# The order of the head pairs in an even layer's attention: two loops made one

### What does this kernel compute?

```python
def even_mixer(a_lat, a_ctx, rows, cols, w_in, q_norm, kv_norm, w_q_up, w_uk, w_uv, rel_bias, w_out, ctx_out):
...
    o_mla_lat, o_mla_ctx = mla_heads(p_lat[..., :MLA_IN], p_ctx[..., :MLA_IN], rows, cols,
                                     q_norm, kv_norm, w_q_up, w_uk, w_uv, ctx_out)
...
    o_na_lat, o_na_ctx = na_heads(na_l[:, :, 0], na_l[:, :, 1], na_l[:, :, 2],
                                  na_c[:, :, 0], na_c[:, :, 1], na_c[:, :, 2], rel_bias, ctx_out)
    o_lat = jnp.concatenate([o_mla_lat, o_na_lat], axis=-1) @ w_out
    o_ctx = jnp.concatenate([o_mla_ctx, o_na_ctx], axis=-1) @ w_out if ctx_out else None
    return o_lat, o_ctx
```

### What was edited?

The two loops over the head pairs become one: for each head pair `hp` and query block `i` the latent heads' pair is appended, and right behind it the neighbourhood heads' pair of the same block. The pairs themselves, their operands, their buffers and what they wait for stay as they are; `work(u, base)` gives the scratch buffers by the position in the list.

```diff
@@ -479,12 +479,9 @@
             for hp in range(4):
                 for i in range(4):
                     nk, qs = T if i >= 2 else CTX, slice(i * P, (i + 1) * P)
+                    bias = [(CTX, nab[:, h, (i - 2) * SEQ:(i - 1) * SEQ]) for h in (2 * hp, 2 * hp + 1)] if i >= 2 else None
                     out.append(pair(len(out), ATT2, [(qf[0:96, h, qs], kf[0:96, h, 0:nk]) for h in (2 * hp, 2 * hp + 1)],
                                     nk, heads(mv, hp), osb[:, hp, qs]))
-            for hp in range(4):
-                for i in range(4):
-                    nk, qs = T if i >= 2 else CTX, slice(i * P, (i + 1) * P)
-                    bias = [(CTX, nab[:, h, (i - 2) * SEQ:(i - 1) * SEQ]) for h in (2 * hp, 2 * hp + 1)] if i >= 2 else None
                     out.append(pair(len(out), ATT2, [(naq[r, hp, qs], nak[r, hp, 0:nk]) for r in HALF],
                                     nk, heads(nav, hp), osb[:, 4 + hp, qs], bias=bias,
                                     need=(("bias_in", 16),) if i >= 2 else ()))
```

### What did one profiled run look like?

How to read it: one execution, slowest core, us unless ns; L and a number is a source line. 1 busy time by engine, 2 the same in 40 slices (tenths; PEclk the granted TensorE clock), 3 DMA queues, 4 the chain that set the end, 5 groups by cost and what they waited for, 6 DMA issues and landing times.

```text
span 2344.7 us, 41804 instructions
## 1 busy us (share of the span) xinstructions
PE 2236.1 (95%) x17494; PEld 1546.2 (66%) x17494; DVE 1027.4 (44%) x2209; ACT 463.0 (20%) x1028; POOL 0.2 (0%) x4
## 2 busy tenths in 40 slices
PE   6999899999999999999999999989999999999998
PEld 3554356899987433333334347558888887788998
DVE  2036757544423222222223307445444643557786
ACT  3010252332312100000002116411001001341110
POOL 0000000000000000000000000000000000000000
PEclk8999999999998999999999999999999999999999
DMA  9265697100063999999992111022222223213442
GB/s 368 90 235 226 256 405 312 57 4 4 22 251 113 381 423 422 421 422 422 422 417 124 54 59 50 19 72 80 82 90 90 90 90 104 73 38 143 165 173 78
DMA packets 59198, 430.73 MB, mean 184 GB/s; under 512 B 6560, under 2 KB 6816, under 8 KB 7456
## 3 DMA queue, kind: packets, MB, share of 16 engines
q1 hardware_dynamic: 57168, 416.31, 45.1%
q10 hardware_dynamic: 1872, 12.10, 1.3%
HBM read 427.34 MB, written 1.05 MB: 183 GB/s over the span
## 4 chain that ended last, share of the span: by engine, by line
PE 84%; DMA 9%; DVE 4%; ACT 1%; issue 1%; SPq 0%; ACTq 0%; DVEq 0%
PE bank L576 81%; DMA arena<-in_w 8%; PE bank L724 2%; DMA ring<-in_w 1%; DVE normed L1810 1%; DMA arena<-in_xin 0%; ACT normed L1466 0%; DVE small L1846 0%; DVE normed L1829 0%; DVE arena L1935 0%; ACT arena L1612 0%; PE bank L1225 0%; PE bank L588 0%; ACT arena L1493 0%; DVE rs_t L1796 0%
## 5 line engine op out<-in xcount | busy, mean ns | idle before, releaser
L576 PE MATMUL bank<-arena 64*64 64x64 f32 (+8 forms) x9250 | 894.4, 294 | 20.1 <-DMA arena<-in_w 5.5
L576 PEld LDWEIGHTS bank<-arena 64*64 64x64 f32 (+5 forms) x9250 | 652.4, 151 | 228.6 <-issue 182.1
L576 PE MATMUL bank<-normed,ring 128*128 128x256 f32 (+2 forms) x2048 | 561.9, 430 | 12.6 <-DVE normed L1829 5.7
L576 PEld LDWEIGHTS bank<-normed,ring 128*128 128x128 f32 x2048 | 367.1, 194 | 194.1 <-issue 151.2
L576 PE MATMUL bank<-ring,arena 128*64 128x512 f32 (+1 forms) x1008 | 210.9, 611 | 13.5 <-DMA ring<-in_w 12.0
L576 PE MATMUL bank<-arena,ring 128*128 128x256 f32 (+1 forms) x1104 | 207.2, 338 | 4.1 <-DVE arena L2490 3.6
L576 PEld LDWEIGHTS bank<-arena,ring 128*128 128x128 f32 x1104 | 178.1, 191 | 21.9 <-DVE arena L2490 4.2
L576 PEld LDWEIGHTS bank<-ring,arena 128*64 128x64 f32 (+1 forms) x1008 | 64.4, 133 | 144.3 <-issue 126.1
L1846 DVE TENSOR_REDUCE small<-bank 128x1 f32<-128x512 f32 (+1 forms) x112 | 63.8, 609 | 94.9 <-PE bank L576 94.9
L2309 DVE TENSOR_TENSOR arena<-arena,bank 128x512 f32<-128x512 f32 x68 | 46.6, 686 | 134.0 <-PE bank L576 132.0
L1719 ACT ACTIVATE arena<-arena 128x256 f32<-128x256 f32 (+1 forms) x88 | 32.0, 363 | 342.0 <-DVE arena L2487 217.0
(11 more groups left out here) (369 smaller groups left out, 1793.6 us busy)
## 6 DMA issues: line engine op xcount, KB each, us to landing
ring<-in_w SPq DMA_DIRECT2D x298, 1024.0 KB, 7.9
arena<-in_w SPq DMA_DIRECT2D x99, 1024.0 KB, 17.5
arena<-in_xin ACTq DMA_DIRECT2D x1, 2048.0 KB, 8.9
arena<-in_nab ACTq DMA_DIRECT2D x1, 2048.0 KB, 11.8
con<-in_con ACTq DMA_DIRECT2D x1, 1472.5 KB, 13.9
sw<-in_sw ACTq DMA_DIRECT2D x1, 1280.0 KB, 5.7
sw<-in_sw ACTq DMA_DIRECT2D x1, 1168.0 KB, 19.7
arena<-in_xin ACTq DMA_DIRECT2D x1, 1024.0 KB, 4.8
```

The source lines that it names most:

```text
L576: return nc.tensor.matmul(o, l, r, start=start, stop=stop, **kw)
```

### How long did it take before?

| | |
|---|---|
| median of 3 runs | 2348.24 us (2345.77 to 2350.48) |
| the profiled execution | 2346.51 us, its span 2344.7 us |
| granted TensorE clock, mean over the span | 0.983 |
| TensorE busy | 2236.1 us, 95% of the span |
| VectorE, ScalarE busy | 1027.4 us, 463.0 us |
| even layer's attention | from 1402.87 to 1497.91 us of the span |

### What was predicted before the run?

TensorE, with hardly a gap in the even layer's attention, was taken as the bound. Middle 0, start +4.03 and end -0.59 gave +3.4 us on a median of 2348.24: 2351.7 us, range 2348.2 to 2355.4.

### What happened to the run time?

Run time stayed within half a per cent, up by 0.22%.

The changed kernel takes 2353.19 us in the median of 20 runs (2349.08 to 2362.18), the kernel before 2348.72 us beside it (20 runs, 2345.77 to 2350.68). The ratio is 1.0022 with a 95% interval of 1.0016 to 1.0028: slower by 0.22%, or 4.5 us by the medians. The forecast was +3.4 us and 2351.7.

What follows compares the result with a forecast made beforehand.

Steps and rivals of the forecast that it cites:

- The middle: Even layer's attention between its ends: same matmul steps in another order, no new waits on TensorE; 0 us.
- The covers: TensorE work hiding each pair's path from scores to scaled probabilities: 1.76 us covers 1.61 today, at least 2.20 after.
- The start: Sixth pair's scores wait for the bias load, landing 11.8 us after issue: 4.07 us later, term +4.03.
- The end: Wait ahead of turning the 31st pair's probabilities becomes covered by larger steps before it; -0.59 us.
- The clock: Behind the bias wait: TensorE's granted clock may fall to 0.50, losing 1.6 or 3.3 us, or stay full.
- A: The forecast case: bias wait and shorter end wait with the clock at full; +3.4 us, 2351.7; chance 0.48.
- B: Rival: idle at the bias wait also lowers TensorE's clock; +5.0 us (2353.3) or +6.7 (2355.0); chance 0.38.
- the short form: Shorter clock fall behind the bias wait: half clock for 3.2 us, losing 1.6 us; +5.0 us, 2353.3.
- Rival C: Start of the attention: bias lands in time, 8.9 us after its issue; +0.5 us, 2348.7; chance 0.08.
- Rival D: TensorE full in name only, the new order fills hidden gaps; far bound +0.4 us, 2348.6; chance 0.06.

Runs made afterwards that it cites:

- by_head_pair: Kernel before, with four latent pairs then four neighbourhood pairs in each head pair, so no bias wait; 2348.20 us in one run, kernel before 2349.93.
- first_head_apart: Changed kernel, with the first head pair's four latent and four neighbourhood pairs apart and alternation only from the second head pair on; 2347.08 us, ratio 0.9997.
- again: Changed kernel measured and traced once more, nothing edited; 2352.52 us, ratio 1.0013.
- look_a: One more trace of the changed kernel, nothing edited; attention 99.92 us, whole time 2353.22 us in one run.
- wait_alone: Kernel before, old order, with its sixth pair made to wait for the bias load that it doesn't read; 2351.56 us, ratio 1.0009.
- long_wait: Changed kernel, with ScalarE issuing the bias load behind the third pair's exponentials; 2352.86 us, ratio 1.0018.
- late_issue: Changed kernel, with ScalarE issuing the bias load behind the first pair's exponentials; 2352.81 us, ratio 1.0020.
- split_bias: Changed kernel, with the bias load cut in two, the first head pair's quarter in a load of its own; 2350.66 us, ratio 1.0008.

### Why was the prediction right, and where it was off?

**The middle: right.** 23.49 us for eight pairs against 23.5; TensorE waits nowhere from the sixth pair to the end, and `by_head_pair` takes the old time to 0.01 us. The covers were enough, as argued from the one that is enough today.

**The start: right.** The term was 4.07, less the 0.04 of idle that the kernel before had; measured 12.05 - 7.80 = 4.25. The load took 11.9 us instead of 11.8, and its issue and the start of the scores add the other 0.1. The prediction said that the start-up's own waits lie inside the bias wait. They do: without the bias, the first trace's sixth scores could start at 1415.77 + 0.59 = 1416.36, 9.48 us after the first score. So 1.68 of the 4.25 us are the start-up's own, and 2.57 are the bias's.

**The end: right.** Term -0.59; `first_head_apart`, with that alone, is 0.58 us shorter.

**The clock: the step that was off.** A and B were taken as two possible cases of the kernel, and the time was A's. In truth both happen, from one execution to the next. The fall was sized rightly: 0.50 for 3.4 us and 1.6 us lost, where the short form had 3.2 us and 1.6. But a median over many runs holds both. Over the five traces of the changed kernel the attention is 3.60, 3.56, 3.53, 5.06 and 4.88 us longer, 4.1 on average; the median of 20 runs moved by 4.5. So of the 1.1 us between the medians' difference and the forecast about 0.6 is what the clock adds on average (an estimate: 1.6 us in two of five traces) and 0.2 the start; the rest is within what whole times here can't tell.

The Trainium skill (TensorE: Matmul & The Clock Gate, section HAM oscillation) says that a DMA wait between groups of matmuls can bring the clock back to its lower rate; the waits in its example are longer than those here. The traces agree that it can, and show that it need not: behind bias waits of over 2 us, in any order, it did in four of seven executions (`again`, `look_a`, `wait_alone`, `long_wait`) and not in the other three. It was at 1.00 in both executions in which matmuls filled the wait, and behind the 1.54 us of `late_issue`. What decides among the seven is open. The prediction let it be decided by how much of the stretch is idle, but in the five traces of the changed kernel idle and busy time around the wait are alike, and the clock differs. Nor does the fall mark the end of the wait: in windows of a quarter of a microsecond it begins 1.4, 1.6 and 1.5 us behind the start of the scores in `again`, `look_a` and `wait_alone`, with TensorE at work, and 0.3 us in `long_wait`. That the filling is what keeps the clock up is not shown: 3 of 7 executions kept it without, so two out of two would come by chance in nearly one case of five.

**Rival C was priced too low.** It put a bias that is there in time at +1.1 - 0.6 = +0.5. Its 1.1 goes by the landing alone, but the start-up's own waits end later than that landing and cost 1.68 us, which the bias wait hides only in A. `split_bias` shows it: no bias wait, and +1.47 in the attention. 0.46 us of that come with the second DMA issue; without it +1.0 would be left, and C's time would have been some 2349.3 (an estimate).

**Rival D fell.** Neither `by_head_pair` (95.03) nor the eight pairs in the middle gave anything back. The Trainium skill (Perfetto Trace Analysis, opening note) distrusts matmul busy time; here that would have forecast a gain that isn't there: TensorE's start-to-start distances already showed that it had no gaps.

**Size against scatter.** At 0.22% the result lies at the bound of 0.2% itself; the batches of the changed kernel gave 1.0022 and 1.0013. That the attention is longer is certain from five traces; whether a median lands beyond the bound depends on the runs. The prediction gave 0.62 to a time within it and 0.36 to one above 2352.9; the median of 2353.19 lies above, near the 2353.3 of B's short form. That nearness is in part luck: 0.5 of the 1.5 us between it and A's 2351.7 is only that the kernel before took 2348.72 in this batch instead of 2348.24.

### What carries over to other kernels?

The new order of the same work cost nothing in the middle, where TensorE had no gaps and every cover was long enough. In such a case look at the two ends: at what a step that moves ahead needs, when that lands, and whether the first steps still cover the start-up's path. If a wait of microseconds comes on TensorE, count it with and without a fallen clock and forecast the mixture, since both can happen with one program. And where a place is small against the scatter of the whole, measure it between two fixed instructions of the trace: with one start read from the trace, the sum then held to 0.07 us in the seven traces with a full clock, while the medians couldn't tell one microsecond.

### What was not expected of the hardware?

The same load of 2 MB took 11.8 us beside two weight tiles of 1 MB, 9.0 when issued 2.7 us after the first score and 7.8 when issued 5.3 us after it. So the load issued 2.7 us later landed 0.3 us earlier after the first score (11.7 against 12.0): beside the two tiles, the earlier issue bought nothing.

The load of the exponential's table on ScalarE starts 0.78 us after the first score with one DMA issue ahead of it, 1.24 us with two (`split_bias`), and 1.42 us with none (`late_issue`), where it only follows VectorE's maxima:

```profile
1406.69 1.28 ACT L1490 ACT_TABLE_LOAD   x1 [1.52 <-DVE small L1847]
```

So an issue more delays the first probabilities by 0.46 us, and one less does so by 0.64. Why the table load runs ahead of the wait for the maxima when an issue stands in front of it wasn't tried.

In two of five executions of one kernel the granted clock was 0.50 for 3.4 us behind a wait of 2.2 to 2.4 us, and in three it stayed at 1.00 behind 2.45 to 2.50 us.
